# Moving the rotary embedding of the latent tokens from VectorE to GpSimd

### What is the reference?

```python
def axial_rope(x):                       # 64-wide heads, latent tokens only
    half = x.shape[-1] // 2; nf = half // 2
    def rot(xp, pos):                    # 16 + 16 columns
        x1, x2 = xp[..., :nf], xp[..., nf:]
        return jnp.concatenate([x1 * cos - x2 * sin, x2 * cos + x1 * sin], axis=-1)
    return jnp.concatenate([rot(x[..., :half], row), rot(x[..., half:], col)], axis=-1)

def trunk_layer(...):
    aq, ai, aff, afb, ag, bq, bk, bv, ga, gb = split_columns(h @ w_in)
    o_a, s_f, s_b = hgrn2_mixer(aq, ai, aff, afb, ag, ...)
    q, k, v = split_heads(bq, 8), split_heads(bk, 2), split_heads(bv, 2)
    o_b = latent_window_attention(axial_rope(q), axial_rope(k), v, ctx_k, ctx_v, sink)
    y = (sigmoid(ga) * (o_a @ w_oa) + sigmoid(gb) * (o_b @ w_ob)) @ w_out
    x = x + gt1 * y
    x = x + gt2 * peer(h2, ...)          # u = w_u[idx]; act = gelu(u . x); sum(g * act * w_v[idx])
```

### What does the change do?

The loop of the rotation is taken out of VectorE's program and put into GpSimd's, with the same operands and the same pacing against the program's order. GpSimd, whose slots in this stage are the gathers, also waits for the tables of cosines and sines, and signals that a tile is rotated.

```diff
--- before.py
+++ after.py
@@ -1268,7 +1268,33 @@
             beside.open(0)
 
             pool.dma_start(ROT, consts[:, P + 640 + NCAND:]).then_inc(rot_in, 16)
-            beside.before(("win", W_AG, 0, 1))
+            pool.wait_ge(rot_in, 16)
+            later = [("win", wc, a, t) for wc, a in ((W_I, 0), (W_I, 1), (W_AG, 0)) for t in range(1, NT)]
+
+            def turn(t, i):
+                beside.before(later[((t - 1) * 8 + i) * len(later) // (8 * LAT // P)])
+
+            for t in range(1, NT):
+                turn(t, 0)
+                pool.wait_ge(win_ready[W_BQ], NT + t + 1)
+                pool.wait_ge(win_ready[W_BKV], t + 1)
+                for i, (src, n, at) in enumerate(((BQ(t), HB, 0), (BKV[:, t, 0:P], GB, 512))):
+                    turn(t, 4 * i)
+                    r1 = RP1[:, at:at + n * HD].rearrange("p (h d) -> p h d", h=n)
+                    r2 = RP2[:, at:at + n * HD].rearrange("p (h f d) -> p h f d", h=n, f=2)
+                    s3 = src.rearrange("p (h d) -> p h d", h=n)
+                    s4 = src.rearrange("p (h f d) -> p h f d", h=n, f=2)
+                    step(nc.gpsimd.tensor_tensor(r1, s3, cosT[:, t - 1, :].unsqueeze(1).to_broadcast([P, n, HD]),
+                                                 ALU.mult))
+                    sn = sinT[:, t - 1, :].rearrange("p (f d) -> p f d", f=2)
+                    for a in range(2):
+                        turn(t, 4 * i + a + 1)
+                        step(nc.gpsimd.tensor_tensor(
+                            r2[:, :, :, a * 16:(a + 1) * 16], s4[:, :, :, (1 - a) * 16:(2 - a) * 16],
+                            sn[:, :, a * 16:(a + 1) * 16].unsqueeze(1).to_broadcast([P, n, 2, 16]), ALU.mult))
+                    turn(t, 4 * i + 3)
+                    step(nc.gpsimd.tensor_tensor(src, RP1[:, at:at + n * HD], RP2[:, at:at + n * HD], ALU.add))
+                pool.sem_inc(rope_ready, 1)
             pool.wait_ge(f_ready, 4)
             pool.wait_ge(q_ready, 8)
             for u in range(1, NT):
@@ -1753,33 +1779,6 @@
             for d in range(2):
                 beside.before(("winT", WIN_T[1 + d], 3))
                 forget(d, 1)
-            dve.wait_ge(rot_in, 16)
-            later = [("win", wc, a, t) for wc, a in ((W_I, 0), (W_I, 1), (W_AG, 0)) for t in range(1, NT)]
-
-            def turn(t, i):
-                beside.before(later[((t - 1) * 8 + i) * len(later) // (8 * LAT // P)])
-
-            for t in range(1, NT):
-                turn(t, 0)
-                dve.wait_ge(win_ready[W_BQ], NT + t + 1)
-                dve.wait_ge(win_ready[W_BKV], t + 1)
-                for i, (src, n, at) in enumerate(((BQ(t), HB, 0), (BKV[:, t, 0:P], GB, 512))):
-                    turn(t, 4 * i)
-                    r1 = RP1[:, at:at + n * HD].rearrange("p (h d) -> p h d", h=n)
-                    r2 = RP2[:, at:at + n * HD].rearrange("p (h f d) -> p h f d", h=n, f=2)
-                    s3 = src.rearrange("p (h d) -> p h d", h=n)
-                    s4 = src.rearrange("p (h f d) -> p h f d", h=n, f=2)
-                    step(V.tensor_tensor(r1, s3, cosT[:, t - 1, :].unsqueeze(1).to_broadcast([P, n, HD]),
-                                                 ALU.mult))
-                    sn = sinT[:, t - 1, :].rearrange("p (f d) -> p f d", f=2)
-                    for a in range(2):
-                        turn(t, 4 * i + a + 1)
-                        step(V.tensor_tensor(
-                            r2[:, :, :, a * 16:(a + 1) * 16], s4[:, :, :, (1 - a) * 16:(2 - a) * 16],
-                            sn[:, :, a * 16:(a + 1) * 16].unsqueeze(1).to_broadcast([P, n, 2, 16]), ALU.mult))
-                    turn(t, 4 * i + 3)
-                    step(V.tensor_tensor(src, RP1[:, at:at + n * HD], RP2[:, at:at + n * HD], ALU.add))
-                dve.sem_inc(rope_ready, 1)
             beside.before(("qkT", 1))
             dve.wait_ge(q_ready, 8)
             for u in range(1, NT):
```

### Where does the old version spend its time?

How to read it: one execution, slowest core, us unless ns; L and a number is a source line. 1 busy time by engine, 2 the same in 40 slices (tenths; PEclk the granted TensorE clock), 3 DMA queues, 4 the chain that set the end, 5 groups by cost and what they waited for, 6 DMA issues and landing times. The chain is left out here.

```text
span 2539.3 us, 27322 instructions
## 1 busy us (share of the span) xinstructions
PE 2006.7 (79%) x6925; PEld 1101.4 (43%) x6925; DVE 1748.4 (69%) x3969; ACT 945.2 (37%) x2456; POOL 938.2 (37%) x774
## 2 busy tenths in 40 slices
PE   6978897966677798778698776887778887687876
PEld 2667844755566543366454222322223222232222
DVE  2732277886776678767787777777777777777764
ACT  1402144223343434312332444444444444344443
POOL 0020022232222122202233554656545666456654
PEclk9998998987888899889899998999999999999999
DMA  8844677851111498859798999999999999999997
GB/s 318 291 150 170 227 297 294 328 209 67 67 67 67 159 339 328 325 217 402 271 367 323 422 421 393 419 422 422 421 400 412 422 422 421 410 406 422 422 421 327
DMA packets 113299, 805.53 MB, mean 317 GB/s; under 512 B 12596, under 2 KB 14006, under 8 KB 17046
## 3 DMA queue, kind: packets, MB, share of 16 engines
q0 software_dynamic: 93760, 680.96, 66.7%
q1 hardware_dynamic: 17704, 118.17, 12.6%
q10 hardware_dynamic: 1712, 4.98, 0.5%
HBM read 800.79 MB, written 3.28 MB: 317 GB/s over the span
## 5 line engine op out<-in xcount | busy, mean ns | idle before, releaser
L1201 POOL DMA_INDIRECT RG<-in_uv,idxs x264 | 351.2, 1330 | 568.0 <-DVE pl L1428 328.0
L945 ACT ACTIVATE agel<-apre 128x1 f32<-128x1 f32 x640 | 129.2, 202 | 990.3 <-DVE apre L1400 987.2
L590 PE MATMUL pl<-RG,BP 128*128 128x512 f32 x576 | 294.0, 636 | 106.7 <-ACT BP L961 106.0
L590 PE MATMUL pl<-RING,BP 128*128 128x512 f32 x576 | 282.2, 621 | 62.2 <-ACT BP L961 60.8
L615 PE MATMUL pa<-HL,RING 128*128 128x512 f32 (+2 forms) x960 | 315.5, 487 | 8.5 <-DVEq L447 8.1
L1400 DVE CUSTOM_DVE_ANT_0 R<-RG,AB 128x1024 f32<-128x1024 f32 x201 | 246.7, 1230 | 101.9 <-DMA RG<-in_uv,idxs 81.9
L1201 POOL DMA_INDIRECT RING<-in_uv,idxs x168 | 253.3, 1508 | 155.7 <-PE pl L590 68.6
L1400 DVE CUSTOM_DVE_ANT_0 R<-RING,AB 128x1024 f32<-128x1024 f32 x168 | 205.9, 1226 | 95.0 <-DMA RING<-in_uv,idxs 78.1
L615 PEld LDWEIGHTS pa<-HL,RING 128*128 128x128 f32 x960 | 166.3, 196 | 149.8 <-issue 119.1
L590 PEld LDWEIGHTS pl<-RG,BP 128*128 128x128 f32 x576 | 99.8, 192 | 294.0 <-ACT BP L961 220.1
L961 ACT ACTIVATE BP<-CT,wexp 128x128 f32<-128x128 f32 x480 | 192.7, 401 | 53.4 <-PE pl L590 15.9
(11 more groups left out here) (277 smaller groups left out, 3133.8 us busy)
## 6 DMA issues: line engine op xcount, KB each, us to landing
RING<-in_in_slabs SPq DMA_DIRECT2D x42, 1024.0 KB, 5.2
RING<-in_pq_slabs SPq DMA_DIRECT2D x24, 1152.0 KB, 5.5
RING<-in_ada_slabs SPq DMA_DIRECT2D x16, 1024.0 KB, 5.2
RING<-in_out_slabs SPq DMA_DIRECT2D x12, 1024.0 KB, 5.6
RG<-in_col_slabs POOLq DMA_DIRECT2D x8, 1024.0 KB, 6.9
RING<-in_o_slabs SPq DMA_DIRECT2D x8, 1024.0 KB, 5.6
RG<-in_uv,idxs POOLq DMA_INDIRECT x297, 12.3
RING<-in_uv,idxs POOLq DMA_INDIRECT x168, 14.5
```

Of the source, the lines that this page charges most:

```text
L590: last = nc.tensor.matmul(acc[:, c * 512:(c + 1) * 512], DG[:, k % 2, :], bufs[k % len(bufs)][:, D + c * 512:D + (c + 1) * 512], start=Fal ...
L945: A(agel[:, par, k:k + 1], apre[:, par, k:k + 1], ACT.Gelu).then_inc(gel_done, 1)
L1201: nc.gpsimd.indirect_dma_start(out=bufs[b], out_offset=None, in_=uv, in_offset=bass.IndirectOffsetOnAxis(ap=idxs[:, par, k:k + 1], axis=0) ...
```

### How long did it take before?

| | |
|---|---|
| median of 3 runs | 2541.14 us (2540.56 to 2552.99) |
| profiled execution | 2541.14 us, span 2539.3 us |
| busy over the span | PE 2006.7, DVE 1748.4, ACT 945.2, POOL 938.2 us |
| 440 to 480 us | DVE 30.20, POOL 10.35 us busy; DMA share 0.92, 343 GB/s |
| 480 to 532 us (the rotation) | DVE 48.25, POOL 13.84, ACT 11.41, PE 43.90 us busy; DMA share 0.74, 272 GB/s |
| 532 to 554 us (qkT) | DVE 19.42, POOL 6.56, PE 6.26 us busy; DMA share 0.80, 292 GB/s |
| mean of a dot, L1400 on RG, BP | 1226 ns |

### What was expected?

The prediction took VectorE to set the pace between 480 and 532 us: about 14 us of rotation removed, less about 7 us lost to operations GpSimd slows, leaves 7 to 8 us gained: 2533 us, range 2524 to 2541 us.

### Did it help?

Slower: a run takes 0.58% more time than it did.

The changed kernel takes 2558.15 us (median of 20 runs, 2552.1 to 2563.65) against 2542.63 us before (20 runs, 2531.12 to 2552.99): ratio 1.0058, 95% interval 1.0048 to 1.0069, so 0.5 to 0.7% slower. The profiled execution of the changed kernel took 2552.47 us (span 2550.6 us), the one of the kernel before 2541.14 us: the two traces differ by 11.3 us and not by the 15.5 us of the medians, and the last 4 us cannot be looked for in them.

A forecast was written before the change was run, and what follows sets the result against it.

The forecast's parts named there:

- The later stages should simply start earlier: Stages behind the rotation: they were to keep the lead won there, 7 to 8 us, by starting earlier.
- VectorE is the limit, and the rotation costs it about 14 us there: Between 480 and 532 us: VectorE sets the pace; its 32 rotation operations cost about 14 us, all on the path.
- GpSimd has room for 18 us of rotation: Same stretch: GpSimd pays about 18 us for queries and keys over four tiles, and idles long enough to hold it.
- Blocked dots: Rotation stretch: some 60% of GpSimd's 18 us meet VectorE operations that slow, so VectorE gives back about 7 us.
- The way to end slower: About twelve gathers held 1 to 2 us each, dots wait, costing over 14 us, near 2552 us; slower by over 0.5%: 0.07.

### Why was the prediction wrong?

The prediction expected the change to gain 7 to 8 us, near 2533 us; the kernel became 15.5 us slower. Two of its steps failed. (A slot, below, is one gather of expert rows by GpSimd with its dot and its sum on VectorE; the rotation stands between 480 and 532 us, the transposes of queries and keys behind it.) The sum had no term for what the edit does to the place of VectorE's later loops in its program, and this cost 11.4 us, the larger part of the slowdown. And GpSimd did not have the room that the sum gave it: with the first effect taken away, the kernel takes 2546.73 us, about 4 us more than before, where 7 to 8 us were to be gained, and that too lies above the stated range of 2524 to 2541 us.

**Main cause: VectorE's loops moved to another place in its program.** Taking the rotation out makes VectorE's program 40 instructions shorter. In the loop of tile 2, some 1100 us behind the change, VectorE then stands still for 4.7 and 5.0 us behind the two backward branches (before, 1.2 us, in a wait for gathered rows) while packets come on an instruction queue, and the two passes take 84.3 and 85.2 us instead of 79.5 and 79.6. With 40 idle instructions put at the start of VectorE's program, and everything else as changed, both passes are back at 79.6 us and the kernel takes 2546.73 us instead of 2558.15: 11.4 of the 15.5 us. The counter-test leaves the rotation on VectorE and only adds 88 idle instructions: the pauses appear (4.7 and 4.6 us) and the kernel goes from 2542.82 to 2551.95 us. That 88 forward acts like 40 back fits a unit of 128 instructions (88 + 40); other shifts were not tried, and that the packets, of 8192 bytes each, are VectorE's is read from their times. The loops of tiles 3 and 4 show no pause, their passes stay near 79.5 us; why they are spared is not shown.

The Trainium skill has the rule for this: "Runtime: NRT & Kernel Launch", section "Instruction fetch mechanics", says that a taken branch whose target is outside the window of loaded code forces a DMA fetch before execution goes on. The trace agrees, with 4.7 us for one branch. The page gives 16 KiB as the unit of a refill; the packets that come with these pauses are 8192 bytes, and here the measurement decides.

**The later stages should simply start earlier.** This step failed twice over. The stretch of the rotation left them no lead: the dot of slot 52, the first one behind the transposes, comes 0.9 us later than before. Then the code took another 10.6 us between slots 272 and 352. The mechanism in itself holds: with the rotation left out on all engines and the loops held in place, the lead of 11.7 us at slot 51, at the end of the transposes, is 11.7 us again at the last slot (8.6 to 14.0 us in between), though 2.2 us of it came from ahead of the rotation.

**VectorE is the limit, and the rotation costs it about 14 us there.** Right in the main: its 32 operations sum to 13.8 us in the trace, and leaving them out gained 10.7 us (7 to 16 us by the interval). With the rotation gone the dots wait 6.5 us for gathered rows, so perhaps not all of it lay on the path, as the prediction had it.

**GpSimd has room for 18 us of rotation.** Wrong, and this is the second cause. The rotation took 31.2 us on GpSimd. Its rows by line after the change (durations in ns: least, median, most):

```profile
L1287 POOL TENSOR_TENSOR HG<-AB,HG x4: 1271/1274/1552, 477.5 to 520.0; 128x512 f32<-128x512 f32 x4
...
L1292 POOL TENSOR_TENSOR HG<-AB,HG x8: 728/1571/1632, 479.2 to 523.0; 128x256 f32<-128x256 f32 x8
...
L1296 POOL TENSOR_TENSOR BP<-HG x4: 456/890/1420, 490.1 to 530.2; 128x128 f32<-128x128 f32 x4
```

The wide operations are as forecast, 1.27 us. The half products were priced at 0.56 us and take 0.73 at least, and 1.6 where they meet VectorE; the keys, priced at 0.9 us a tile as a quarter of the queries, take 1.5 at least. With the least time of each form the rotation would take some 22 us; the other 9 are the extra time of operations that, in the trace, overlap one of VectorE's dots. The idle time that was to hold all this was time in which GpSimd waited for VectorE's sums, so that it could send the next gather at once. The waits of the kernel before, from 480 to 554 us, show it:

```profile
POOL RG L1201 <- DVE pl L1428: 43.8, 14, 4.8
...
POOL EB L1201 <- DVE pl L1428: 11.9, 4, 4.3
```

This time cannot be spent while a gather waits behind. Eleven gathers and 31 us of rotation fill the 54 us from the first operation of the rotation to the last, and GpSimd becomes the engine that sets the pace: its gathers leave 3.2 to 7.7 us after their buffer is free instead of 0.8, and the dots wait for rows. With the rotation on GpSimd and the loops back in place the kernel takes 14.6 us more than without any rotation; on VectorE it takes 10.7 us more. The move of the work alone thus gains nothing and loses about 4 us (ratio 1.0017, 1.0000 to 1.0034, or 0 to 9 us). How these 4 us divide between late gathers and mutual blocking was not tried by a run of its own.

**Blocked dots.** The prediction took 7 us for VectorE's operations that GpSimd slows. Adding up what they took above their usual time in the stretch gives about 5 us: one dot of 2.33 us instead of 1.23 is among them, and half of it, 2.6 us, are two casts and a copy with a single input (a cast of 128x16 took 1.53 us instead of 0.18). The term was some 2 us too large; what was left out is that the blocking works in both directions, with 9 us on GpSimd's side. The Trainium skill, "SBUF — State Buffer", section "Who interferes with whom", says that a VectorE instruction with two inputs in SBUF contends with a GpSimd instruction that reads SBUF, and that this contention is an exclusive lock. The trace agrees: dots and half products took up to 1.1 and 0.9 us longer, and VectorE's sum into PSUM, with one input in SBUF, stayed at 1.28 us.

**The way to end slower.** The prediction named it, and gave 0.07 to ending slower by over 0.5%: gathers held 1 to 2 us by the rotation, dots that wait, near 2552 us. The mechanism occurred, and with more than twice the delay; but on its own it makes 2547 us, not 2552. The rest is the code, which this way did not contain.

### What carries over to other kernels?

Before work goes to an engine that issues gathers, count what that engine would then do between two gathers: its idle time is no room if others wait behind it, and work that keeps it full makes it the one that sets the pace. Price both directions of blocking, not only that of the engine which is relieved. And when instructions are added or removed ahead of a loop, compare the time of the loop's passes and the count of instruction packets in both traces: here a loop in which code is fetched again cost more than the move of the work, and 40 idle instructions in an early wait put it back.

### What was not expected of the hardware?

A loop of 304 recorded instructions on VectorE runs its passes in 79.5 us or in 84 to 85 us by its place in the program alone. At the bad place VectorE stands still for 4.6 to 5.0 us at each of the two backward branches, and DMA in the loop falls from 422 to 409 GB/s (1640 to 1815 us). And 40 instructions of an unused semaphore cost nothing that shows where the engine waits anyway: VectorE's first operation starts at 8.15 us with them and at 8.11 us in the kernel before.
